# Weight strips of an encoder layer: the low half is made by VectorE alone, and GpSimd only issues DMAs

## The chip, the cores and the metric

The kernel runs on one core of one Trainium2 chip. The metric is the device time of one launch in microseconds (us). Engines are named as in the profile: PE is TensorE's matmuls, PEld its weight loads, DVE is VectorE, ACT is ScalarE, POOL is GpSimd, SP is SyncE, which only issues DMAs here. L92 is line 92 of the kernel.

## The reference

One layer over 2048 tokens of 1024 features, all float32: a gated short convolution, cross-attention into 256 memory tokens, and an expert-choice mixture of 16 experts, each with the 256 tokens that it likes best.

```
xn = rms_norm(h, norm_mix);  h = h + short_conv_mixer(xn, conv_w_in, conv_w, conv_w_out)
h = h + memory_cross_attention(rms_norm(h, norm_xattn), rms_norm(mem, norm_mem), w_q, w_kv, w_o)
# expert_choice_moe, on xn = rms_norm(h, norm_ffn)
probs = softmax(xn @ router);  aff, idx = top_k(probs.T, 256)
xe  = xn[idx]
hid = silu(xe @ w_gate) * (xe @ w_up)
h   = h.at[idx].add((hid @ w_down) * aff)
out = rms_norm(h, norm_final)
```

## The kernel before

**Strips.** TensorE multiplies float32 numbers as two halves: a high half, which is the number rounded to float32r, and a low half, which is what is left. Activations are split once. Weights come from HBM in strips of 128 partitions by 2048 columns (1 MB), 296 in all: 8 for the memory's keys and values, 48 for the convolution's input projection, 4 to 16 at a time for the other projections of the front part, and 12 for each of the 16 experts. There are two slots of each of `w_raw`, `w_hi` and `w_lo`, and strip g lives in slot g mod 2. A strip passes through five engines:

1. SP loads `w_raw` (`Strips.load`, L69 to L75), once both low halves of strip g-2 are made, since these were the last readers of that slot.
2. ACT makes `w_hi` (`split_hi`, L77 to L81), once the strip is loaded and PE is done with strip g-2 (semaphore `used`).
3. DVE makes columns 0 to 1535 of `w_lo` by a subtraction of `w_hi` from `w_raw` (`split_lo`, L86).
4. POOL makes columns 1536 to 2047 in the same way (`split_lo_pool`, L92).
5. PE waits for both counters (`ready`, L95 to L97) and multiplies.

```
 90          pool.wait_ge(self.hi_done, g + 1)
 96          pe.wait_ge(self.lo_vector, g + 3)
 97          pe.wait_ge(self.lo_pool, g + 3)
```

**Order.** Each engine's program is written out by hand, and each engine works strictly in that order. So a strip's split stands at a place in ACT's, DVE's and POOL's programs, among their other work. In one expert (L1525 and after for DVE) a step f of four takes two strips, 2f and 2f+1 (gate and up). When PE is done with strip 2f+1, ACT copies two PSUM banks (L1386), makes `w_hi` of strip 2f+3 (L81), computes silu (L1390), waits for DVE's product `hid` (L1539), rounds it (L1392), and goes on to `w_hi` of strip 2f+4. DVE adds the banks (L1531), makes `w_lo` of strip 2f+3, then `hid` (L1539), its low half (L1541), and then `w_lo` of strip 2f+4. Strips 8 to 11 are the down projection. Between strips 7 and 8 PE turns the next expert's 256 rows (L1641). Strips 12 and 13 of an expert are strips 0 and 1 of the next.

**POOL's other work.** POOL also issues the DMAs that store results. In the expert loop, behind the splits of strips 2 to 13 of expert e, it copies two index columns (L1327, L1339), scatters expert e's result into the residual by two indirect DMAs with addition (L1336), and gathers expert e+2's rows by two more (L1303). Only then does it come to its split of strip 2 of expert e+1.

**Selection.** Between the front part and the experts a search of 15 rounds finds each expert's 256 tokens (L1451 to L1512). `w_lo` of the first two strips stands in DVE's order there, at L1480 and L1503.

Of the kernel before, what the change touches and what calls it, by code (L numbers as in the profile page):

```python
# [21 lines left out]
F32 = mybir.dt.float32  # L22
# [20 lines left out]
E = 16  # L43
# [7 lines left out]
POOL_PART = 512  # L51
# [4 lines left out]
class Strips:  # L56
# [3 lines left out]

    def __init__(self, nc, ctx, name, raw, hi, lo):
        self.raw, self.hi, self.lo = raw, hi, lo
        self.loaded = [ctx.enter_context(nc.semaphore(f"{name}_strip_loaded{i}")) for i in range(2)]
        self.hi_done = ctx.enter_context(nc.semaphore(f"{name}_strip_hi"))
        self.lo_vector = ctx.enter_context(nc.semaphore(f"{name}_strip_lo_vector"))
        self.lo_pool = ctx.enter_context(nc.semaphore(f"{name}_strip_lo_pool"))
        self.used = ctx.enter_context(nc.semaphore(f"{name}_strip_used"))

    def load(self, sp, g, slot, source, blocks, spare=None):  # L69
        sp.wait_ge(self.lo_vector, g + 1)  # L70
        sp.wait_ge(self.lo_pool, g + 1)
        if spare is not None:
            apart(sp, spare)
        sp.dma_start(self.raw[:, slot, :].rearrange("p (k n) -> p k n", k=blocks), source).then_inc(
            self.loaded[slot], STEP)  # L75

    def split_hi(self, act, g, slot):  # L77

        act.wait_ge(self.loaded[slot], g * (STEP // 2) + (STEP - slot * STEP // 2))
        act.wait_ge(self.used, g + 1)  # L80
        act.activation(self.hi[:, slot, :], self.raw[:, slot, :], ACT.Copy).then_inc(self.hi_done, 1)  # L81

    def split_lo(self, dve, g, slot):
        dve.wait_ge(self.hi_done, g + 1)
# [10 lines left out]
    def ready(self, pe, g):  # L95
        pe.wait_ge(self.lo_vector, g + 3)
        pe.wait_ge(self.lo_pool, g + 3)  # L97

    def done(self, engine, g):
        engine.wait_ge(self.used, g + 3)  # L100

    def views(self, slot, blocks):
        return (self.hi[:, slot, :].rearrange("p (k n) -> p k n", k=blocks),
                self.lo[:, slot, :].rearrange("p (k n) -> p k n", k=blocks))

    def open(self, dve=None, pool=None, pe=None):
        if dve is not None:
            dve.sem_inc(self.lo_vector, 2)
        if pool is not None:
            pool.sem_inc(self.lo_pool, 2)  # L110
        if pe is not None:
            pe.sem_inc(self.used, 2)
# [26 lines left out]
def build(nc, x, mem, norm_mix, norm_xattn, norm_mem, norm_ffn, norm_final, conv_w_in, conv_w, conv_w_out,  # L139
# [76 lines left out]
    def front():  # L216
        pctx = ExitStack()
        sem = lambda name: pctx.enter_context(nc.semaphore(name))
        strips = Strips(nc, pctx, "front", w_raw, w_hi, w_lo)
# [49 lines left out]
        added = sem("at_added")  # L269
# [37 lines left out]
        with nc.Block() as block:  # L307
            @block.sync
            def _(sp):
# [3 lines left out]
                for g in range(CONV0):  # L313
                    half, kh = g // 2, g % 2
                    strips.load(sp, g, g % 2, kv[:, 4 * kh:4 * kh + 4, T * half:T * half + T], 4)
# [4 lines left out]
                def conv_tile(i, n, last):  # L320
                    for s in range(NS):
                        c, kh = COLUMNS[s // 2], s % 2
                        strips.load(sp, i * NS + (CONV0 + s), s % 2, w_in[:, 4 * kh:4 * kh + 4, c:c + T], 4)
# [14 lines left out]
                for s in range(4):  # L338
                    half, kh = s // 2, s % 2
                    strips.load(sp, ATT0 + s, s % 2, w_co[:, 4 * kh:4 * kh + 4, T * half:T * half + T], 4)  # L340

                def attend_tile(i, n, last):
                    for s in range(8 if last else NS):
                        w = (w_qv, w_ov, w_co)[s // 4]
                        half, kh = s // 2 % 2, s % 2
                        strips.load(sp, i * NS + (BODY0 + s), s % 2, w[:, 4 * kh:4 * kh + 4, T * half:T * half + T], 4)
# [13 lines left out]
            def _(pool):  # L360

                strips.open(pool=pool)
                pool.sem_inc(v_free, 1)
                pool.memset(ones[:, :], 1.0).then_inc(const_step, 1)
# [4 lines left out]
                for g in range(2):  # L369
                    strips.split_lo_pool(pool, g, g % 2)  # L370
# [11 lines left out]
                for g in range(2, CONV0 + 2):  # L382
                    strips.split_lo_pool(pool, g, g % 2)


                def conv_tile(i, n, last):
                    def split(s):
                        strips.split_lo_pool(pool, i * NS + (CONV0 + s), s % 2)

# [9 lines left out]
                    for s in range(2, 8):  # L399
                        split(s)  # L400
                    store(0)
                    split(8)
                    split(9)
                    release(0)
                    for s in range(10, 14):
                        split(s)
# [10 lines left out]
                for s in range(2, 6):  # L417
                    strips.split_lo_pool(pool, ATT0 + s, s % 2)

                def attend_tile(i, n, last):  # L420
                    def split(s):
                        if s < 8 or not last:
                            strips.split_lo_pool(pool, i * NS + (BODY0 + s), s % 2)

                    for s in range(2, 10):
                        split(s)
# [3 lines left out]
                    split(10)  # L430
# [3 lines left out]
                    split(11)  # L434
                    split(12)
# [3 lines left out]
                    split(13)  # L439
                    if not last:  # L440
# [4 lines left out]
                        pool.wait_ge(stored, i * 3 * STEP + 3 * STEP)  # L445
                tiles_loop(pool, attend_tile)

            @block.scalar
            def _(act):
# [11 lines left out]
                strips.split_hi(act, 1, 1)  # L461
# [30 lines left out]
                for half in range(4):  # L492
                    strips.split_hi(act, 2 * half + 2, 0)
                    strips.done(act, 2 * half + 1)
# [6 lines left out]
                    strips.split_hi(act, 2 * half + 3, 1)  # L501
# [10 lines left out]
                def conv_tile(i, n, last):  # L512
                    def split(s):
                        strips.split_hi(act, i * NS + (CONV0 + s), s % 2)

                    def read_c(half):
                        strips.done(act, i * NS + (CONV0 + 6 * half + 1))
# [53 lines left out]
                strips.split_hi(act, ATT0 + 2, 0)  # L571
                strips.split_hi(act, ATT0 + 3, 1)
                half_squares(0, 0, 1)
                strips.split_hi(act, ATT0 + 4, 0)
# [4 lines left out]
                strips.split_hi(act, ATT0 + 5, 1)  # L579

                def attend_tile(i, n, last):
                    def split(s):
                        if s < 8 or not last:
                            strips.split_hi(act, i * NS + (BODY0 + s), s % 2)

                    for half in range(2):
                        split(2 + 2 * half)
                        strips.done(act, i * NS + (BODY0 + 1 + 2 * half))
# [53 lines left out]
            def _(dve):  # L642
# [15 lines left out]
                strips.split_lo(dve, 1, 1)  # L658
# [22 lines left out]
                for half in range(4):  # L681
                    strips.split_lo(dve, 2 * half + 2, 0)
# [9 lines left out]
                    strips.split_lo(dve, 2 * half + 3, 1)  # L692
# [16 lines left out]
                def conv_tile(i, n, last):  # L709
                    chain = Chain(dve, chain_sem, i * PER + 6)  # L710

                    def split(s):
                        strips.split_lo(dve, i * NS + (CONV0 + s), s % 2)

                    def half_work(half):
# [4 lines left out]
                        strips.done(dve, i * NS + (CONV0 + 2 * f + 3))  # L720
# [18 lines left out]
                        strips.done(dve, i * NS + (CONV0 + 2 * f + 5))  # L739
# [67 lines left out]
                strips.split_lo(dve, ATT0 + 2, 0)  # L807
                strips.split_lo(dve, ATT0 + 3, 1)
                dve.wait_ge(at_x_loaded, STEP)
                strips.done(dve, ATT0 + 1)  # L810
                add_half(0, 0)
                strips.split_lo(dve, ATT0 + 4, 0)
                strips.done(dve, ATT0 + 3)
# [898 lines left out]
```

## Time and profile before

| what | us |
|---|---|
| median of three runs | 2724.91 |
| lowest and highest run | 2723.82, 2727.23 |
| span of the profiled execution, first to last instruction | 2727.1 |
| nearest of the three run times to that span | 2727.23 |
| POOL busy in it with its part of `w_lo` (L92, 296 times) | 748.8 |
| DVE busy in it with its part of `w_lo` (L86, 296 times) | 573.0 |

The profile's page has a row for each engine (busy time, share of the span, instructions), and 40 equal slices of the span with a digit for each engine. The trace behind it is asked by views: waits (who waited for whom, with total, count and longest), the timeline (each instruction with start, duration and, in brackets, the idle time before it and what ended that), windows (busy time by stretch, with the clock that TensorE was granted, where 1.00 is 2.4 GHz and 0.50 is 1.2 GHz), and DMAs from issue to landing. A matmul's duration is that of a pipelined instruction: from one start to the next is what it costs.

### The profile page before, as it was taken

The page shows a single profiled execution, that of the slowest core. Times are in us where ns is not written, and L with a number is a line of the kernel's source. Part 1 is how long each engine was busy: PE and PEld are TensorE (multiplying, and loading weights), DVE is VectorE, ACT ScalarE, POOL GpSimd, SP SyncE. Part 2 cuts the span into 40 slices and gives each one's busy share as a digit, 9 for nine tenths or more (in the row PEclk, how much of TensorE's full clock was granted, in tenths as well). Part 3 has the DMA queues.
Part 4 walks back from the last instruction along what each step waited for, and adds up shares of the span by engine and source line. Part 5 has one row for each costly group of instructions (what it writes and reads, how often), then busy time and mean ns, then how long its engine had stood idle before and what let it go on. Part 6 is the DMA issues. An engine that isn't in the chain of part 4 may idle for free.

```text
span 2727.1 us, 30972 instructions
## 1 busy us (share of the span) xinstructions
PE 2457.5 (90%) x12071; PEld 2054.6 (75%) x12071; DVE 1353.6 (50%) x1661; ACT 1028.2 (38%) x1239; POOL 874.9 (32%) x431
## 2 busy tenths in 40 slices
PE   6999999998999999999629999999999999999991
PEld 6888888876887888878517777778777777777771
DVE  4444444443444444454464555555555555555555
ACT  4322222222434434433214344444444444444442
POOL 3211112111121121121103554554445454454441
PEclk9999999999999999999858999999999999999996
DMA  6434343442233242241214565655656656655667
GB/s 197 137 108 139 109 139 109 139 139 93 93 137 142 78 170 94 93 140 50 106 52 142 186 200 185 200 185 174 196 185 200 194 191 199 200 168 184 187 217 263
DMA packets 259734, 416.97 MB, mean 153 GB/s; under 512 B 14833, under 2 KB 145937, under 8 KB 259649
## 3 DMA queue, kind: packets, MB, share of 16 engines
q1 hardware_dynamic: 235840, 353.98, 38.5%
q0 software_dynamic: 16384, 61.19, 7.8%
q10 hardware_dynamic: 7424, 0.61, 0.2%
q8 instruction: 60, 0.98, 0.2%
q14 instruction: 26, 0.20, 0.0%
HBM read 364.23 MB, written 51.53 MB: 152 GB/s over the span
## 4 chain that ended last, share of the span: by engine, by line
issue 24%; POOL 18%; PE 3%; DVE 3%; DMA 1%; ACT 1%; POOLq 0%; DVEq 0%; SPq 0%; ACTq 0%
POOL w_lo L92 15%; POOL residual L1336 2%; PE ps L1656 1%; DVE h L1453 1%; PE ps L1657 1%; ACT w_hi L81 0%; POOL h L1303 0%; POOL vin L1303 0%; DMA h<-residual,indices 0%; DMA residual<-xs,indices 0%; DMA w_raw<-in_moe_w_gate 0%; PE ps L1609 0%; PE ps L203 0%; PE ps L205 0%; PE ps L204 0%
## 5 line engine op out<-in xcount | busy, mean ns | idle before, releaser
L92 POOL TENSOR_TENSOR w_lo<-w_raw,w_hi 128x512 fp32r<-128x512 f32 x296 | 748.8, 2532 | 1661.9 <-ACT w_hi L81 1651.6
L86 DVE TENSOR_TENSOR w_lo<-w_raw,w_hi 128x1536 fp32r<-128x1536 f32 x296 | 573.0, 1936 | 826.9 <-ACT w_hi L81 825.5
L81 ACT ACTIVATE w_hi<-w_raw 128x2048 fp32r<-128x2048 f32 x296 | 567.1, 1916 | 789.0 <-PE ps L205 663.0
L1656 PE MATMUL ps<-act_lo,w_hi 128*128 128x512 f32 x1024 | 377.1, 410 | 37.7 <-POOL w_lo L92 36.9
L1656 PE MATMUL ps<-act_hi,w_hi 128*128 128x512 f32 x1024 | 379.7, 412 | 32.7 <-POOL w_lo L92 29.2
L203 PE MATMUL ps<-w_hi,q_hi 128*128 128x512 f32 x768 | 302.9, 394 | 20.0 <-POOL w_lo L92 13.2
L205 PE MATMUL ps<-w_hi,q_lo 128*128 128x512 f32 x768 | 300.1, 391 | 0.0
L204 PE MATMUL ps<-w_lo,q_hi 128*128 128x512 f32 x768 | 299.9, 391 | 0.0
L1657 PE MATMUL ps<-act_hi,w_lo 128*128 128x256 f32 x1024 | 294.0, 287 | 0.0
L1657 PE MATMUL ps<-act_lo,w_lo 128*128 128x256 f32 x1024 | 293.0, 286 | 0.0
L203 PE MATMUL ps<-act_hi,w_hi 128*128 128x512 f32 (+1 forms) x704 | 270.4, 384 | 11.2 <-DVE k_lo L686 4.3
L1656 PEld LDWEIGHTS ps<-act_lo,w_hi 128*128 128x128 f32 x1024 | 199.4, 195 | 95.2 <-issue 48.6
L205 PE MATMUL ps<-act_hi,w_lo 128*128 128x512 f32 (+1 forms) x704 | 269.6, 383 | 0.0
L204 PE MATMUL ps<-act_lo,w_hi 128*128 128x512 f32 (+1 forms) x704 | 269.4, 383 | 0.0
L1656 PEld LDWEIGHTS ps<-act_hi,w_hi 128*128 128x128 f32 x1024 | 200.4, 196 | 90.7 <-issue 43.8
L1657 PEld LDWEIGHTS ps<-act_hi,w_lo 128*128 128x128 f32 x1024 | 201.8, 197 | 0.0
L1657 PEld LDWEIGHTS ps<-act_lo,w_lo 128*128 128x128 f32 x1024 | 200.5, 196 | 0.0
L203 PEld LDWEIGHTS ps<-w_hi,q_hi 128*128 128x128 f32 x768 | 144.6, 188 | 58.6 <-issue 23.5
L205 PEld LDWEIGHTS ps<-w_hi,q_lo 128*128 128x128 f32 x768 | 144.7, 188 | 30.4
L204 PEld LDWEIGHTS ps<-w_lo,q_hi 128*128 128x128 f32 x768 | 144.6, 188 | 28.9
L203 PEld LDWEIGHTS ps<-act_hi,w_hi 128*128 128x128 f32 x704 | 134.3, 191 | 37.8 <-DVE k_lo L686 4.5
L205 PEld LDWEIGHTS ps<-act_hi,w_lo 128*128 128x128 f32 x704 | 134.3, 191 | 25.2
(251 smaller groups left out, 3349.1 us busy)
## 6 DMA issues: line engine op xcount, KB each, us to landing
w_raw<-in_moe_w_gate SPq DMA_DIRECT2D x64, 1024.0 KB, 5.2
w_raw<-in_moe_w_up SPq DMA_DIRECT2D x64, 1024.0 KB, 5.2
w_raw<-in_moe_w_down SPq DMA_DIRECT2D x64, 1024.0 KB, 5.1
w_raw<-in_conv_w_in SPq DMA_DIRECT2D x48, 1024.0 KB, 5.1
w_raw<-in_conv_w_out SPq DMA_DIRECT2D x16, 1024.0 KB, 5.1
w_raw<-in_xattn_w_q SPq DMA_DIRECT2D x16, 1024.0 KB, 5.1
w_raw<-in_xattn_w_o SPq DMA_DIRECT2D x16, 1024.0 KB, 5.2
h<-in_x SPq DMA_DIRECT2D x6, 2048.0 KB, 11.6
```

The source lines that it names most:

```text
L81: act.activation(self.hi[:, slot, :], self.raw[:, slot, :], ACT.Copy).then_inc(self.hi_done, 1)
L86: dve.tensor_tensor(self.lo[:, slot, 0:a], self.raw[:, slot, 0:a], self.hi[:, slot, 0:a].bitcast(F32), ALU.subtract).then_inc(self.lo_vect ...
L92: pool.tensor_tensor(self.lo[:, slot, a:], self.raw[:, slot, a:], self.hi[:, slot, a:].bitcast(F32), ALU.subtract).then_inc(self.lo_pool, 1)
L203: pe.matmul(o, lhs[0], rhs[0], start=first, stop=False)
L204: pe.matmul(o, lhs[0], rhs[1], start=False, stop=False)
L205: return pe.matmul(o, lhs[1], rhs[0], start=False, stop=last)
L1336: pool.indirect_dma_start(sum_d, bass.IndirectOffsetOnAxis(ap=scatter_index[n][:, c:c + 1], axis=0), y[n][:, c, :], None, compute_op=ALU.a ...
L1453: ins = dve.tensor_scalar(compared[:, j, :], by_expert, cand[:, j + 1:j + 2].bitcast(F32), None, ALU.is_ge, ALU.add, accum_out=count[:, j: ...
L1656: pe.matmul(o, hi[:, k, c], xt[n][:, k, :], start=k == 0, stop=False)
L1657: last = pe.matmul(o[:, 0:CAP], lo[:, k, c], xt[n][:, k, 0:CAP], start=False, stop=k == KB - 1)
```

## The change

`split_lo_pool`, its semaphore `lo_pool` and the constant `POOL_PART` are gone. `split_lo` subtracts all 2048 columns on DVE. `load` and `ready` wait for the one counter `lo_vector`. In POOL's program all calls of the split are gone, so that its DMAs and index copies stand next to one another. The slots are passed as lists, whose lengths (two, as before) stand where the number 2 stood; strip numbers are passed as a base and an offset. One semaphore is new: `r_free`, which POOL raises when the router's probabilities of a tile are stored, and for which DVE waits before it writes the next tile's logits into the same buffer.

```diff
-POOL_PART = 512
...
     def split_lo(self, dve, base, s):
         raw, split = s % self.raws, s % self.splits
         dve.wait_ge(self.hi_done, base + s + 1)
-        a = STRIP - POOL_PART
-        dve.tensor_tensor(self.lo[:, slot, 0:a], self.raw[:, slot, 0:a], self.hi[:, slot, 0:a].bitcast(F32),
+        dve.tensor_tensor(self.lo[split], self.raw[raw], self.hi[split].bitcast(F32),
                           ALU.subtract).then_inc(self.lo_vector, 1)
-    def split_lo_pool(self, pool, g, slot):
-        pool.wait_ge(self.hi_done, g + 1)
-        a = STRIP - POOL_PART
-        pool.tensor_tensor(self.lo[:, slot, a:], self.raw[:, slot, a:], self.hi[:, slot, a:].bitcast(F32),
-                           ALU.subtract).then_inc(self.lo_pool, 1)
...
     def load(self, sp, base, s, source, blocks, spare=None):
         sp.wait_ge(self.lo_vector, base + s + 1)
-        sp.wait_ge(self.lo_pool, g + 1)
...
     def ready(self, pe, base, s):
         pe.wait_ge(self.lo_vector, base + s + 1 + self.raws)
-        pe.wait_ge(self.lo_pool, g + 3)
...
                     def read_logits():
                         dve.wait_ge(logits_turned, i + 1)
+                        dve.wait_ge(r_free, i + 1)
...
                 def expert(e, n, steps, fills, has_next, has_second):
-                    for s in range(2, NS + 2 if has_next else NS):
-                        strips.split_lo_pool(pool, e * NS + s, s % 2)
-                        if s == 6 and not has_next:
-                            pool.wait_ge(scattered, E * CB * STEP)
-                            pool.sem_inc(summed, 1)
+                    if not has_next:
+                        pool.wait_ge(scattered, E * CB * STEP)
+                        pool.sem_inc(summed, 1)
                     pool.tensor_copy(scatter_index[n], index[:, bass.ds(e * CB, CB)]).then_inc(index_step, 1)
                     pool.wait_ge(index_step, steps + 1)
                     pool.wait_ge(freed, fills)
```

POOL's program at the end of an even expert of the loop, before: the last of twelve splits, the scatter, the gather of the expert after next.

```order
L92 TENSOR_TENSOR w_lo<-w_raw,w_hi 128x512 [waits back_strip_hi]
L1327 ISA
L1327 COPY indices<-index 128x2
L1328 REGISTER_ALU
L1329 ISA [waits index_step]
L1330 ISA [waits ex_freed]
L1336 DMA residual<-xs,indices 2048x1024 [waits scattered]
```

The same place in the changed kernel, where L1291 to L1300 are what L1327 to L1336 were.

```order
L1291 COPY indices<-index 128x2
L1292 REGISTER_ALU
L1293 ISA [waits index_step]
L1294 ISA [waits ex_freed]
L1300 DMA residual<-xs,indices 2048x1024 [waits scattered]
L1300 DMA residual<-xs,indices 2048x1024
L1303 ISA
L1303 COPY indices<-index 128x2
L1272 DMA h<-normed_rows,indices 128x1040 [waits index_step]
L1272 DMA h<-normed_rows,indices 128x1040
```

What moved: nothing of a strip stands ahead of the scatter or behind the gather any more; what the scatter waits for is `ex_freed`, DVE's count, in which expert e's result stands.

DVE's program in the first step f of an even expert, before:

```order
L86 TENSOR_TENSOR w_lo<-w_raw,w_hi 128x1536 [waits back_strip_hi]
L1534 ISA
L1535 REGISTER_ALU [waits silu_done]
L1537 ISA [waits ex_freed]
L1537 COPY stat<-h 128x2
L1539 TENSOR_TENSOR vin<-h,vin 128x512
L1541 TENSOR_TENSOR q_lo<-vin,q_hi 128x2x256 [waits hid_hi_done]
```

The same place in the changed kernel:

```order
L87 TENSOR_TENSOR w_lo<-w_raw,w_hi 128x2048 [waits back_strip_hi]
L1497 ISA
L1498 REGISTER_ALU [waits silu_done]
L1500 ISA [waits ex_freed]
L1500 COPY stat<-h 128x2
L1502 TENSOR_TENSOR vin<-h,vin 128x512
L1504 TENSOR_TENSOR q_lo<-vin,q_hi 128x2x256 [waits hid_hi_done]
```

What moved: nothing in the order; the subtraction is 2048 columns wide where it was 1536.

## Rows read from the trace of the kernel before

**Rows 1.** The page, part 1: busy us, share of the span, instructions.
```profile
PE 2457.5 (90%) x12071; PEld 2054.6 (75%) x12071; DVE 1353.6 (50%) x1661; ACT 1028.2 (38%) x1239; POOL 874.9 (32%) x431
```

**Rows 2.** Windows, front part and experts: PE, PEld, DVE, ACT, POOL busy, clock, DMA.
```profile
0.00:1353.00 1353.00, 1287.91 (x6112) 1072.63 (x6112) 603.61 (x783) 453.14 (x682) 265.14 (x137) 0.98 0.35 120
1440.00:2598.00 1158.00, 1079.10 (x5522) 906.92 (x5523) 622.76 (x523) 510.08 (x463) 560.57 (x263) 0.97 0.59 187
```

**Rows 3.** PE's waits over the whole span: total us, times, longest.
```profile
PE ps L1656 <- POOL w_lo L92: 66.1, 40, 4.4
PE ps L203 <- POOL w_lo L92: 13.2, 14, 1.0
PE ps L203 <- DVE w_lo L86: 3.2, 2, 2.4
```

**Rows 4.** Timeline, end of expert 4 and strips 2 and 3 of expert 5.
```profile
1829.18 1.61 POOL L1336 DMA_INDIRECT residual<-xs,indices  x1 [1.00 <-POOL indices L1327]
1830.83 1.76 DVE L86 TENSOR_TENSOR w_lo<-w_raw,w_hi 128x1536 fp32r<-128x1536 f32 x1 [3.93 <-ACT w_hi L81]
...
1837.34 4.15 DVE L86 TENSOR_TENSOR w_lo<-w_raw,w_hi 128x1536 fp32r<-128x1536 f32 x1 [1.00 <-ACT w_hi L81]
1837.39 2.48 POOL L92 TENSOR_TENSOR w_lo<-w_raw,w_hi 128x512 fp32r<-128x512 f32 x2
1838.80 0.77 PE L1656 MATMUL ps<-act_lo,w_hi 128*128 128x512 f32 x1 [4.41 <-POOL w_lo L92]
```

**Rows 5.** Windows: the 5.9 us of PE's work after that wait.
```profile
1838.80:1844.70 5.90, 5.90 (x18) 5.03 (x19) 4.06 (x4) 0.63 (x1) 1.07 (x1) 0.50 1.03 365
```

**Rows 6.** Timeline, strips 5 and 6 of expert 5.
```profile
1855.83 1.76 DVE L86 TENSOR_TENSOR w_lo<-w_raw,w_hi 128x1536 fp32r<-128x1536 f32 x1 [1.00 <-ACT w_hi L81]
1855.87 2.85 POOL L92 TENSOR_TENSOR w_lo<-w_raw,w_hi 128x512 fp32r<-128x512 f32 x1 [3.66 <-ACT w_hi L81]
1857.50 1.78 DVE L1539 TENSOR_TENSOR vin<-h,vin 128x512 f32<-128x512 f32 x1
...
1858.87 0.47 PE L1656 MATMUL ps<-act_lo,w_hi 128*128 128x512 f32 x1 [0.46 <-POOL w_lo L92]
...
1859.85 1.91 ACT L81 ACTIVATE w_hi<-w_raw 128x2048 fp32r<-128x2048 f32 x1
...
1861.84 2.87 POOL L92 TENSOR_TENSOR w_lo<-w_raw,w_hi 128x512 fp32r<-128x512 f32 x1 [3.11 <-ACT w_hi L81]
```

**Rows 7.** Groups of instructions, shapes apart: count, busy us, mean ns, idle before.
```profile
L1541 DVE TENSOR_TENSOR q_lo<-vin,q_hi 128x512 fp32r<-128x512 f32 x64 | 44.3, 693 | 44.7 <-ACT q_hi L1392 44.7
```

**Rows 8.** Timeline, PE: first matmuls of strips 3, 4, 10 and 11; transposes.
```profile
1847.16 0.40 PE L1656 MATMUL ps<-act_lo,w_hi 128*128 128x512 f32 x1
...
1852.71 0.40 PE L1656 MATMUL ps<-act_lo,w_hi 128*128 128x512 f32 x1
...
1876.51 1.91 PE L1641 MATMUL ps<-ident,h 128*128 128x128 f32 x16
...
1890.45 0.47 PE L203 MATMUL ps<-w_hi,q_hi 128*128 128x512 f32 x1 [0.90 <-POOL w_lo L92]
...
1895.98 0.39 PE L203 MATMUL ps<-w_hi,q_hi 128*128 128x512 f32 x1
```

**Rows 9.** Timeline, PE: strip 1 of expert 0, strips 0 and 2 of expert 15.
```profile
1448.03 0.40 PE L1656 MATMUL ps<-act_hi,w_hi 128*128 128x512 f32 x1
...
2597.72 0.40 PE L1656 MATMUL ps<-act_lo,w_hi 128*128 128x512 f32 x1
...
2610.13 0.47 PE L1656 MATMUL ps<-act_lo,w_hi 128*128 128x512 f32 x1 [1.16 <-POOL w_lo L92]
```

**Rows 10.** Timeline, selection: DVE's second split.
```profile
1411.69 1.75 DVE L86 TENSOR_TENSOR w_lo<-w_raw,w_hi 128x1536 fp32r<-128x1536 f32 x1
```

**Rows 11.** DMA issues of the whole span: count, KB each, median us to landing.
```profile
w_raw<-in_moe_w_gate SPq DMA_DIRECT2D x64, 1024.0 KB, 5.2
```

**Rows 12.** The same, of DMAs issued at 1838.5 to 1842.
```profile
w_raw<-in_moe_w_gate SPq DMA_DIRECT2D x1, 1024.0 KB, 7.1
```

More of the change, by code:

```diff
@@ L107, in open, with ready, done, views @@
+    def ready(self, pe, base, s):
+        pe.wait_ge(self.lo_vector, base + s + 1 + self.raws)
+    def done(self, engine, base, s):
+        engine.wait_ge(self.used, base + s + 1 + self.splits)
+    def views(self, s, blocks):
+        split = s % self.splits
+        return (self.hi[split].rearrange("p (k n) -> p k n", k=blocks),
+                self.lo[split].rearrange("p (k n) -> p k n", k=blocks))
+    def open(self, dve=None, pe=None):
         if dve is not None:
-            dve.sem_inc(self.lo_vector, 2)
@@ L218, in front @@
         sem = lambda name: pctx.enter_context(nc.semaphore(name))
-        strips = Strips(nc, pctx, "front", w_raw, w_hi, w_lo)
+        strips = Strips(nc, pctx, "front", [w_raw[:, i, :] for i in range(2)], [w_hi[:, i, :] for i in range(2)],
+                        [w_lo[:, i, :] for i in range(2)])
         NS = 12
@@ L314, in _ @@
                     half, kh = g // 2, g % 2
-                    strips.load(sp, g, g % 2, kv[:, 4 * kh:4 * kh + 4, T * half:T * half + T], 4)
+                    strips.load(sp, 0, g, kv[:, 4 * kh:4 * kh + 4, T * half:T * half + T], 4)
                     if g == 3:
@@ L339, in _ @@
                     half, kh = s // 2, s % 2
-                    strips.load(sp, ATT0 + s, s % 2, w_co[:, 4 * kh:4 * kh + 4, T * half:T * half + T], 4)
+                    strips.load(sp, 0, ATT0 + s, w_co[:, 4 * kh:4 * kh + 4, T * half:T * half + T], 4)
                 def attend_tile(i, n, last):
@@ L345, in attend_tile @@
                         half, kh = s // 2 % 2, s % 2
[L346 removed]
+                        strips.load(sp, i * NS, BODY0 + s, w[:, 4 * kh:4 * kh + 4, T * half:T * half + T], 4)
                         if s == 3 and not last:
@@ L492, in _ @@
                 for half in range(4):
-                    strips.split_hi(act, 2 * half + 2, 0)
-                    strips.done(act, 2 * half + 1)
+                    strips.split_hi(act, 0, 2 * half + 2)
+                    strips.done(act, 0, 2 * half + 1)
                     if half < 2:
@@ L681, in _ @@
                 for half in range(4):
-                    strips.split_lo(dve, 2 * half + 2, 0)
+                    strips.split_lo(dve, 0, 2 * half + 2)
                     dve.wait_ge(kv_hi, KB + half + 1)
@@ L965, in _, with columns @@
                 turn_x(1)
-                def columns(group, first, pair, wait_data):
+                def columns(group, base, first, pair, wait_data):
                     for kh in range(2):
-                        strips.ready(pe, first + kh)
-                        hi, lo = strips.views(kh, 4)
+                        strips.ready(pe, base, first + kh)
+                        hi, lo = strips.views(first + kh, 4)
                         for m in range(4):
@@ L1022, in turn_rows, with rows_out @@
                         ins.then_inc(turned, 1)
-                def rows_out(first, pair, half, wait_data):
+                def rows_out(base, first, pair, half, wait_data):
                     for kh in range(2):
-                        strips.ready(pe, first + kh)
-                        hi, lo = strips.views(kh, 4)
+                        strips.ready(pe, base, first + kh)
+                        hi, lo = strips.views(first + kh, 4)
                         for t in range(TB):
@@ L1060, in attend_tile @@
                             pe.wait_ge(n1_lo, i * KB + KB)
-                        columns(half, first + 2 * half, (act_hi, act_lo),
+                        columns(half, base, first + 2 * half, (act_hi, act_lo),
                                 (lambda kk: pe.wait_ge(n1_lo, i * KB + (kk + 1))) if half == 0 else None)
@@ L1134, in back @@
         sem = lambda name: pctx.enter_context(nc.semaphore(name))
-        strips = Strips(nc, pctx, "back", w_raw, w_hi, w_lo)
+        strips = Strips(nc, pctx, "back", [w_raw[:, i, :] for i in range(2)], [w_hi[:, i, :] for i in range(2)],
+                        [w_lo[:, i, :] for i in range(2)])
         BITS = 30
@@ L1252, in load @@
                         blocks = 4
-                    strips.load(sp, g, s % 2, source, blocks, spare)
+                    strips.load(sp, e * NS, at, source, blocks, spare)
                 for s in range(4):
@@ L1304, in gather @@
                             ap=gather_index[n][:, c:c + 1], axis=0)).then_inc(gathered[n], STEP)
-                for n in range(2):
-                    strips.split_lo_pool(pool, n, n)
                 pool.wait_ge(rows_written, (3 * TILES - 1) * STEP)
@@ L1558, in expert @@
                     for half in range(2):
-                        strips.done(dve, e * NS + 10 + half)
+                        strips.done(dve, e * NS, 10 + half)
                         for c in range(CB):
```

161 lines of the change are left out of this document (65 added, 96 removed).

## The prediction

> **What bounds the kernel now.** The page's first part comes first [rows 1]: PE is busy for 90% of the span, DVE for half, POOL for a third. A share is a mean over stages, so windows come next [rows 2]. PE is busy for 1288 of 1353 us in the front part and for 1079 of 1158 us while the experts run; DVE is busy for 54% there, POOL for 48%. So PE sets the pace, and a change of another engine is worth what it gives or takes of PE's idle time, and of PE's clock behind it. PE's waits tell whose that is [rows 3]: 66.1 + 13.2 = 79.3 us are put down to POOL's part of the low half, 3.2 us to DVE's.
>
> The timeline shows two kinds of such waits. The first is at the end of each expert [rows 4]. DVE makes its part of strip 2 of the next expert from 1830.83 to 1832.59. POOL's part stands in its program behind the scatter (begun at 1829.18) and the gather, and comes at 1837.39. PE has been idle for 4.41 us when it goes on at 1838.80. And it goes on at half speed: for the next 5.9 us the granted clock is 0.50, which is 1.2 GHz [rows 5]. That is a second loss of about half of such a stretch. The second kind is small and inside an expert [rows 6]: DVE's part of strip 5 lasts from 1855.83 to 1857.59, POOL's from 1855.87 to 1858.72, and PE starts on the strip at 1858.87, 0.15 us behind POOL's end.
>
> **The change, part by part.** *DVE's wider instruction.* A DVE subtraction out of SBUF takes 0.69 us for 512 columns [rows 7] and 1.76 us for 1536 [rows 4], so 1.07 us for each 1024 columns, and 1.76 + 0.53 = 2.29 us for 2048. That is 0.53 us more per strip, 296 x 0.53 = 157 us of DVE over the span. There is no row for 2048 columns in this form; two rows of the same form bound it well.
>
> *POOL's part goes.* It takes 2.85 us for 512 columns, but most of that is a wait: DVE's product L1539, 512 columns wide like L1541, lasts 1.78 instead of 0.69 us right behind DVE's part [rows 6, 7], and ends 0.56 us behind POOL's end. So the parts run one after the other: POOL's 1.1 us begin when DVE's 1.76 us end, and then DVE waits for POOL. With DVE alone the strip is ready at 1855.83 + 2.29 = 1858.12 instead of 1858.72, 0.60 us earlier, although DVE's instruction is longer; and the product ends at 1858.12 + 0.69 = 1858.81 instead of 1859.28, 0.47 us earlier.
>
> The Trainium skill, "Perfetto Trace Analysis", section "Optimizing Scalar/DVE Operations", says the reverse of what this change does: where VectorE is not saturated but makes other engines wait, breaking instructions up may let the work complete sooner. By that rule the undivided subtraction would be ready 0.53 us later than two parts side by side, and four waited-for strips in each expert would lose some 4 x 15 x 0.53 = 32 us. By the rows the parts are not side by side, and the undivided one is sooner by 0.60 us; the rows decide here.
>
> *What PE gets inside an expert.* A gate or up strip with no wait takes PE 1852.71 - 1847.16 = 5.55 us, a down strip 1895.98 - 1890.45 = 5.53 us, the 16 transposes 1.9 us [rows 8]. Strip 5: PE is done with strip 4 at 1852.71 + 5.55 = 1858.26, and the strip is there at 1858.12 + 0.15 = 1858.27. That is a dead heat instead of 0.6 us lost. Strip 6: its high half starts behind the product's rounding, 0.47 us earlier, at 1859.38; with 1.91 for it, 0.03, 2.29 and 0.15 it is there at 1863.76, and PE is free at 1858.27 + 5.55 = 1863.82. No wait, where POOL's end [rows 6] gave one until 1864.86. Strip 10 waits for 0.90 us [rows 8] behind the same chain, which is shorter by 0.47 + 0.60 = 1.07 us: no wait.
>
> *What PE gets between experts.* Strip 2 of expert 5 is there at 1830.83 + 2.29 + 0.15 = 1833.27; PE was free at 1838.80 - 4.41 = 1834.39. So there is no wait and nothing for the clock to fall for. What is late next is strip 3: DVE's start at 1837.34 was set by PE's end of strip 1 and ACT's work, which stay; with 2.29 + 0.15 it is there at 1839.78, and PE is then free at 1834.4 + 5.55 = 1839.95.
>
> *One expert.* 8 x 5.55 + 1.9 + 4 x 5.53 = 68.4 us with no wait at all. I add 0.5 for the dead heats of strips 3, 5, 7 and a little slack, and take **68.9 us**. From strip 1 of expert 0 (1448.03) to strip 0 of expert 15 (2597.72) [rows 9] there are 14 whole experts and one without its first strip. Before: 1149.7 us. After: 14 x 68.9 + (68.9 - 5.55) = 1028.0 us. Gain 121.7 us, of which the waits for POOL are about half; the rest is the half clock and the ends of pipelines behind each wait. The last expert's strip 2 gives 1.2 more [rows 9].
>
> *What it costs.* In the selection nothing hides two splits that stand in DVE's chain [rows 10]: 2 x 0.53 = 1.1 us. The two in the set-up stand before PE's first weights: 0.5, bounded by 0 and 1.1. In the front part 104 strips give DVE 55 us more beside its 604 of 1353 [rows 2]. They are hidden by PE's work on the strip before; if that cover were gone each would cost 0.53. PE waited only 3.2 us for DVE's part in all [rows 3], two waits, so I take 0, bounded by 3 us gained (POOL's small waits there) and 5 lost. The wait for `r_free` ends with a store that has a whole tile's time: 0. POOL's earlier stores: 0, as nobody waits for them.
>
> *DMAs.* SP waits for one counter and issues each load 0.6 us earlier. The scatter and gather no longer stand behind POOL's splits and come some us earlier, beside the loads of strips 3 and 4. A load takes 5.2 us [rows 11], and 7.1 us when issued beside the gathers [rows 12]. Strip 4's load can go out at 1833.3, when strip 2's low half is made; at 7.1 us it lands at 1840.4. Its high half isn't due before strip 3's low half (1839.63), the product (0.69) and its rounding (0.6): 1840.9. So 0, with little to spare.
>
> *Sum.* -121.7 - 1.2 + 1.1 + 0.5 = -121.3 us on the profiled span of 2727.1 us, so 2605.8. The median run is 2.2 us below that span: **2604 us** forecast, 4.4% less.
>
> **The rivals.**
> *Loads become the wait.* For: the margin of strip 4 is 0.5 us, and scatters and gathers slow a load by 1.9 us. The Trainium skill, "Trainium Kernel Development and Optimization", section "Key Constraints", says that DMAs from the SP, ACT and POOL queues all run on the same 16 engines and interleave; the trace agrees, 7.1 against 5.2 us [rows 11, 12]. Against: by the sum above even 7.1 us is in time. One or two loads late by 1.9 us at each of 14 ends of experts cost 27 to 53 us: 2631 to 2657.
> *The wait at the end of an expert stays.* DVE's wider instruction might be held up by POOL's scatter and gather as it was by POOL's two splits, when it lasted 4.15 us [rows 4]. Then only the waits inside an expert go, 0.6 + 0.5 + 0.5 + 0.9, about 2.5 us in each: 37 us, 2688. Against: the instruction at 1830.83 took its plain 1.76 us while the scatter ran.
> *DVE becomes the bound, and the kernel is slower.* DVE works in order, and what POOL did beside it is now in its queue. The point from which this decides is when DVE's work for an expert passes PE's 68.4 us. With nothing hidden, 157 us go onto the path and the 79 us of waits for POOL come off: 2725 + 78 = 2803. The skill's page "Perfetto Trace Analysis", same section, gives the condition: offloading, even to GpSimd, may make sense if VectorE is saturated. Against: 623 us busy in the experts, and 95 more for 179 strips, are 718 of about 1037 us: 69%, in which the waits for POOL are still counted.
>
> **How the numbers follow.** Chances: the forecast 0.74, late loads 0.17, the wait stays 0.05, DVE the bound 0.04. The range of the forecast alone: 68.4 us per expert, 3 us from the front part and no cost in the selection give 2592; 69.4 us and 5 lost in the front give 2616. The range for 8 in 10 goes down to 2590 and up to 2640, through the first half of the late loads. A measurement of this kernel tells some 0.2% (5 us) from no change. The first three cases are all faster by more; of the last I give 0.03 to slower and 0.01 to no change. Faster 0.96.
>
> **What would show it.** Right: PE's waits have no large row for a low half; the first matmuls of strips 1, 2, 3 at the end of an expert stand 5.55 us apart with the clock at 1.00; L1502 lasts 0.69 us always; DVE's subtraction lasts 2.29 us; the same strip of neighbouring experts is 69 us apart. Wrong: PE waits for L87 at strips 3, 5 or 7 by more than 0.2 us (the dead heats are lost), ACT waits for `w_raw` at strips 3 to 5 (late loads), or subtractions of 3 us and more (held up by POOL).

## The result and the profile after

The changed kernel takes 2654.72 us (median of 4 runs, 2649.75 to 2660.58), against 2724.36 us of the kernel before (4 runs): a ratio of 0.974, with a 95% interval of 0.9722 to 0.9757. That is 2.6% less, where 4.4% was forecast, and it lies outside the range of 2590 to 2640. The profiled execution is the fastest of the four, with a span of 2648.0 us.

The page's first part shows what the change did to the engines [rows 1]: POOL has lost 712 us and 296 instructions, DVE has only 29 us more.

```profile
PE 2422.5 (91%) x12070; PEld 2035.2 (77%) x12071; DVE 1382.9 (52%) x1661; ACT 1030.8 (39%) x1239; POOL 163.1 (6%) x135
```

The groups of DVE's instructions, shapes apart (count, busy us, mean ns, idle time before), show the wide subtraction and the product that had been held up to 1.78 us [rows 6]:

```profile
L87 DVE TENSOR_TENSOR w_lo<-w_raw,w_hi 128x2048 fp32r<-128x2048 f32 x296 | 678.2, 2291 | 776.8 <-ACT w_hi L82 775.4 <-DVE stat L711 1.1 <-DVE h L1441 0.2
...
L1502 DVE TENSOR_TENSOR vin<-h,vin 128x512 f32<-128x512 f32 x64 | 43.8, 684 | 0.0
```

The subtraction lasts 2.29 us, as worked out; the product is back at 0.68 us everywhere. By the forecast's 296 x 0.53 the wider instruction costs DVE 157 us; as DVE is only 29 us busier, about 128 us of that came back, 52.5 of them in the product (96.3 us before, 43.8 now).

PE's waits from 1500 to 2610 us (total us, times, longest) answer to [rows 3]:

```profile
PE ps L1619 <- DVE w_lo L87: 36.4, 14, 3.2
PE ps L1619 <- DVE xs L1524: 4.3, 15, 0.3
```

The waits for POOL, 79 us in all, are gone, those inside an expert among them. But there is a new large row for a low half: 14 waits, one for each whole expert, of 2.6 us on average. The timeline of expert 5 says which strip it is. It has POOL's four DMAs, SP's load, and then ACT, DVE and PE (start, duration, what; in brackets the idle time before and its releaser):

```profile
1800.29 3.38 POOL L1300 DMA_INDIRECT residual<-xs,indices  x1 [61.45 <-DVE xs L1524]
1803.97 1.59 POOL L1300 DMA_INDIRECT residual<-xs,indices  x1 [0.30 <-issue]
...
1806.59 2.59 POOL L1272 DMA_INDIRECT h<-normed_rows,indices  x1 [0.83 <-POOL indices L1303]
...
1808.55 0.37 SPq L74 DMA_DIRECT2D w_raw<-in_moe_w_gate  x1
...
1809.48 0.97 POOL L1272 DMA_INDIRECT h<-normed_rows,indices  x1 [0.30 <-issue]
...
1819.06 1.92 ACT L82 ACTIVATE w_hi<-w_raw 128x2048 fp32r<-128x2048 f32 x1 [2.91 <-DMA w_raw<-in_moe_w_gate]
...
1821.00 2.29 DVE L87 TENSOR_TENSOR w_lo<-w_raw,w_hi 128x2048 fp32r<-128x2048 f32 x1 [4.14 <-ACT w_hi L82]
...
1823.35 0.50 PE L1619 MATMUL ps<-act_lo,w_hi 128*128 128x512 f32 x1 [2.58 <-DVE w_lo L87]
```

Read from the bottom: PE waits 2.58 us for DVE's low half of strip 4, DVE for ACT's high half, and ACT for the load, which is a DMA. The row of PE names DVE, but DVE had been idle for 4.14 us. The load went out at 1808.55, between the second scatter and the second gather. The DMA issues of that moment (KB each, us to landing) show how it fared [rows 11, 12]:

```profile
w_raw<-in_moe_w_gate SPq DMA_DIRECT2D x1, 1024.0 KB, 10.4
```

The window of the load's time (its last three numbers are the granted clock, the DMA share and GB/s):

```profile
1808.55:1818.96 10.41, 10.41 (x61) 9.09 (x60) 4.94 (x6) 4.04 (x5) 1.79 (x3) 1.00 1.05 314
```

It took 10.4 us, with all 16 DMA engines busy throughout. In 6 of the 14 whole experts the clock falls behind this wait, as it did behind the old one [rows 5]; here in expert 3, 0.50 being 1.2 GHz:

```profile
1679.20:1682.60 3.40, 3.40 (x13) 2.92 (x12) 2.84 (x3) 0.64 (x2) 0.00 (x0) 0.50 0.94 301
```

From PE's first matmuls in the timelines, meaned over experts 1 to 14: the us from one strip's start to the next (s11-0 is from strip 11 to the next expert's strip 0), the whole expert, and the us from issue to landing of three strips' loads. The first two rows are the two kernels; the experiments below follow. Times are medians of the runs.

```
                         s1-2  s2-3  s3-4  s4-5  s5-6  s7-8  s11-0  expert  load4 load6 load8   run
before                   9.68  7.68  5.75  6.08  5.94  7.56   5.47   77.40   7.17  5.17  5.08  2724.4
changed                  5.58  5.59  8.41  6.36  5.59  7.41   5.89   72.65  10.48  5.22  5.08  2654.7
no scatter, no gather    5.56  5.56  5.67  5.65  5.66  7.39   5.89   69.25   5.08  5.15  4.95  2607.5
gathers late             5.60  5.60  5.74  5.69  5.64  7.40   5.89   69.43   7.73  5.20  6.39  2608.3
scatters, gathers late   5.60  5.59  5.63  5.62  5.66 10.07   5.89   72.50   5.09  5.27 10.81  2647.7
four raw buffers         5.57  5.57  5.67  5.65  5.66  7.39   5.89   69.26   5.08 10.42  5.13  2607.9
first wait dropped       5.65  5.66  8.67  6.99  5.61  7.40   5.44   73.22  10.84  5.11  4.98  2658.7
gathers late + dropped   5.65  5.66  6.08  5.75  5.68  7.39   5.44   69.49   8.26  5.45  6.55  2607.9
four raw + dropped       5.65  5.66  5.65  5.65  5.66  7.39   5.44   68.91   5.31 11.04  5.19  2602.7
no scatter               5.60  5.60  5.66  5.65  5.66  7.40   5.89   69.35   5.29  5.31  5.06  2606.5
before, POOL reordered   5.67  6.10  6.03  5.97  7.10  7.50   5.47   73.26   5.83  7.90  5.19  2665.2
```

The steps s1-2 and s2-3, where the old wait and its half clock were, are down to 5.58 us as forecast. What came in their place stands at s3-4 (2.8 us over the others) and s4-5 (0.7).

### The profile page after: what moved, and what is told of

Read it like the earlier page. It is cut to its first block and busy times, and to the rows that moved or that the text cites. A ratio compares the mean times of both kernels' runs of the same rounds, so it can differ in the third digit from the quotient of the medians.

```text
span 2648.0 us, 30094 instructions
## 1 busy us (share of the span) xinstructions
PE 2422.5 (91%) x12070; PEld 2035.2 (77%) x12071; DVE 1382.9 (52%) x1661; ACT 1030.8 (39%) x1239; POOL 163.1 (6%) x135
## 5 line engine op out<-in xcount | busy, mean ns | idle before, releaser
L87 DVE TENSOR_TENSOR w_lo<-w_raw,w_hi 128x2048 fp32r<-128x2048 f32 x296 | 678.2, 2291 | 776.8 <-ACT w_hi L82 775.4
L1619 PE MATMUL ps<-act_hi,w_hi 128*128 128x512 f32 x1024 | 366.7, 402 | 21.9 <-DVE w_lo L87 17.3
L1619 PE MATMUL ps<-act_lo,w_hi 128*128 128x512 f32 x1024 | 366.2, 402 | 21.4 <-DVE w_lo L87 19.1
L1619 PEld LDWEIGHTS ps<-act_hi,w_hi 128*128 128x128 f32 x1024 | 194.5, 190 | 74.5 <-DVE w_lo L87 16.9
L1619 PEld LDWEIGHTS ps<-act_lo,w_hi 128*128 128x128 f32 x1024 | 195.0, 190 | 73.0 <-DVE w_lo L87 21.3
L1620 PEld LDWEIGHTS ps<-act_hi,w_lo 128*128 128x128 f32 x1024 | 195.6, 191 | 0.0
L196 PEld LDWEIGHTS ps<-act_hi,w_hi 128*128 128x128 f32 x704 | 134.0, 190 | 35.3 <-DVE act_lo L630 4.1
L198 PEld LDWEIGHTS ps<-act_hi,w_lo 128*128 128x128 f32 x704 | 134.0, 190 | 25.1
L197 PEld LDWEIGHTS ps<-act_lo,w_hi 128*128 128x128 f32 x704 | 134.0, 190 | 24.9
```

The lines of the kernel that those rows point to most:

```text
L87: dve.tensor_tensor(self.lo[split], self.raw[raw], self.hi[split].bitcast(F32), ALU.subtract).then_inc(self.lo_vector, 1)
L196: pe.matmul(o, lhs[0], rhs[0], start=first, stop=False)
L197: pe.matmul(o, lhs[0], rhs[1], start=False, stop=False)
L198: return pe.matmul(o, lhs[1], rhs[0], start=False, stop=last)
L1619: pe.matmul(o, hi[:, k, c], xt[n][:, k, :], start=k == 0, stop=False)
L1620: last = pe.matmul(o[:, 0:CAP], lo[:, k, c], xt[n][:, k, 0:CAP], start=False, stop=k == KB - 1)
```

## The experiments

In all but the last the edit is to the changed kernel. The theory is a **collision**: strip 4's load now runs beside the scatters and gathers, which lengthen it. The first rival is a **chain**: strip 4 is late because of the order of work on ACT and DVE at an expert's end, whatever the transfers do. The second is **bandwidth**: loads, scatters and gathers do not fit into 69 us at all. The experiments ran on three chips, on which the kernel before took 2724.4, 2727.8 and 2723.7 us; each ratio is to the kernel before on the same chip.

**The traffic taken out.** This kernel leaves out the gathers and scatters of the loop over the experts; DMAs of 1 KB raise their semaphores.

```diff
...
-                    for c in range(CB):
+                    for c in range(CB if has_second else 0):
+                        pool.dma_start(primed[:, 2 + 2 * n + c, :], row_d[0:16, 0:16]).then_inc(scattered, STEP)
+                    for c in range(0 if has_second else CB):
                         pool.indirect_dma_start(sum_d, bass.IndirectOffsetOnAxis(ap=scatter_index[n][:, c:c + 1], axis=0),
...
-                        gather(n)
+                        gather(n, False)
```

> Leaves out work: inside the loop over the experts the rows are neither gathered nor scattered (DMAs of 16 x 64 bytes stand in their places and raise the same semaphores). Collision theory (the scatters and gathers, which now run beside strip 4's load, lengthen it from 5.1 to 10.4 us, and PE waits 2.85 us at strip 4 with up to 1.6 us of half clock behind it): strip 4's load takes 5.0 to 5.5 us, the step from strip 3 to strip 4 falls from 8.41 to 5.5-5.7 us and the one after it from 6.36 to 5.6 us, an expert from 72.65 to 69.0 us, the run to 2595-2610 us. Chain theory (strip 4 is late because its high and low halves queue behind the work at the boundary on ACT and DVE, whatever the transfers do): the step stays above 7.5 us and the run at 2645-2661 us.

2607.47 us (2606.61 to 2610.71), ratio 0.9573 (0.9558 to 0.9587). The load takes 5.1 us and PE has no wait for a low half of over 0.2 us. The window of strip 4's load in one of the experts shows the DMA engines busy for 0.64 of the time, instead of all of it:

```profile
1867.45:1872.51 5.06, 5.06 (x31) 4.42 (x30) 2.39 (x3) 4.00 (x4) 0.00 (x0) 1.00 0.64 207
```

The chain theory is out: ACT's and DVE's work is all there, and strip 4 is in time.

**The gathers later.**

```diff
                     if has_second:
+                        pool.wait_ge(strips.lo_vector, e * NS + 20)
                         pool.tensor_copy(gather_index[n], index[:, bass.ds(e * CB + 2 * CB, CB)]).then_inc(index_step, 1)
```

> GpSimd issues the two gathers only when the low half of the next expert's strip 5 is made, about 20 us later than now. Collision theory: only the scatters are left beside strip 4's load, for some 5 us of it; the load takes 7 to 8 us, the wait at strip 4 falls below 0.7 us, the gathers then lengthen the loads of strips 8 or 9, whose wait lies partly behind the transposes; an expert takes 69.3-70.5 us, the run 2603-2625 us. Chain theory: no change, 2645-2661 us. If the scatters alone make the load late, the step at strip 4 stays above 7.5 us and the run above 2635 us.

2608.30 us (2606.30 to 2609.33), ratio 0.9571 (0.9556 to 0.9585), with all the work done. Strip 4's load still has the scatters beside it and takes 7.7 us; PE no longer waits for it. The gathers now cost strip 8's load 1.3 us, which nobody notices. So the transfers need not be fewer, only not all at once: a load of 7.7 us costs PE 0.07 us, one of 10.5 us 2.7 us. The last expert of the changed kernel says the same with no edit: nothing is gathered beside its strip 4, the load takes 7.7 us, and the step s3-4 is 5.65 us.

**Scatters and gathers later, still together.**

```diff
+                    if has_second:
+                        pool.wait_ge(strips.lo_vector, e * NS + 20)
                     pool.sem_inc(y_free, 1)
...
                     if has_second:
+                        pool.wait_ge(strips.lo_vector, e * NS + 21)
                         pool.tensor_copy(gather_index[n], index[:, bass.ds(e * CB + 2 * CB, CB)]).then_inc(index_step, 1)
```

> GpSimd issues the scatters only when the low half of the next expert's strip 5 is made and the gathers when that of strip 6 is: all four still one behind the other as in the changed kernel, but some 20 us later. Collision theory: strip 4 is on time (step 5.6-5.8 us), and the load issued while all four are in flight, that of strip 7 or 8, takes 9-10.5 us in its place; as strip 8 has 1.9 us of transposes ahead of it, PE waits 0.5 to 2 us there; an expert takes 69.7-71.5 us, the run 2613-2640 us. Place theory (the boundary itself, where the scatters meet y, makes them harmful, and elsewhere they cost nothing): no load over 8 us, an expert at 69.3 us, the run 2604-2610 us. Chain theory: strip 4 as late as ever, 2645-2661 us.

2647.71 us (2639.78 to 2656.43), ratio 0.972 (0.969 to 0.9749). The wait has moved with the traffic: strip 4 is in time, strip 8's load takes 10.8 us and step s7-8 grows by 2.7 us. The time is above the 2640 given: the load takes longer than the 9 to 10.5 us expected, and PE waits for more than strip 8's low half. ACT's row and PE's in the timeline of one expert:

```profile
1846.61 1.92 ACT L82 ACTIVATE w_hi<-w_raw 128x2048 fp32r<-128x2048 f32 x1 [3.89 <-DMA w_raw<-in_moe_w_down]
...
1851.67 0.49 PE L196 MATMUL ps<-w_hi,q_hi 128*128 128x512 f32 x1 [2.42 <-DVE vin L1497]
```

PE's releaser is now a sum, L1497: PE waits for it before the down projection, and DVE makes it, in some 0.65 us, behind strip 8's subtraction. Again the chain ends at the load. The place theory, by which the transfers hurt only at an expert's end, is out.

**More lead for the loads.** Two more buffers for raw strips; the attention's keys and values, no longer needed, give up their memory.

```diff
...
+        w_more = pctx.enter_context(nc.sbuf_tensor("w_more", [P, 2, STRIP], F32))
-        strips = Strips(nc, pctx, "back", [w_raw[:, i, :] for i in range(2)], [w_hi[:, i, :] for i in range(2)],
+        strips = Strips(nc, pctx, "back", [t[:, i, :] for t in (w_raw, w_more) for i in range(2)], [w_hi[:, i, :] for i in range(2)],
                         [w_lo[:, i, :] for i in range(2)])
```

> Four buffers in place of two for raw strips in the experts' part (in the memory that the attention's keys and values had), so that each load is issued two strips (11 us) earlier. Collision theory: a load may take 10.4 us and still land in time; no wait at strip 4 and none elsewhere, an expert takes 69.0-69.4 us, the run 2595-2612 us. Bandwidth theory (12 MB of strips and the scattered and gathered rows together don't fit into 69 us of the DMA engines, so that any lead is eaten up): the wait only moves, to strips 5 to 9, and the run stays above 2635 us. Chain theory: no change, 2645-2661 us.

2607.89 us (2606.26 to 2609.67), ratio 0.9569 (0.9554 to 0.9583). The collision is as large as ever, but it now meets strip 6's load, issued two strips ahead. That load in the DMA issues:

```profile
w_more<-in_moe_w_gate SPq DMA_DIRECT2D x1, 1024.0 KB, 10.6
```

It lands in time, and no step shows it. So the bandwidth theory is out too: the DMA engines have room over an expert as a whole (from 1500 to 2500 us their share is 0.67 in this run); what lacked was lead.

**The 0.4 us ahead of strip 0.** PE's second row of waits above is for y, the expert's weighted result (`xs` in the rows), which DVE makes behind the subtraction of the next expert's strip 0. Strip 0's matmuls write other banks than y is read from, so the wait can be replaced by one for the turned rows alone.

```diff
-                        pe.wait_ge(freed, e * NF + f + 1)
+                        if f > 0:
+                            pe.wait_ge(freed, e * NF + f + 1)
...
+                    if has_next:
+                        pe.wait_ge(freed, e * NF + NF)
```

> PE no longer waits for the first half of y before strip 0 of the next expert (that strip needs only the low half of the turned rows, which is made long before); it waits at the expert's end for those instead. If PE's 0.29 us ahead of strip 0 is y, which DVE makes behind the wider subtraction of strip 12: the step from strip 11 to strip 0 falls from 5.89 to 5.5 us, and the run by 15 x 0.4 = 6 us against the changed kernel. Rival: strip 4's load lands when the scatters let it, so PE waits there for longer by what it gained: the step falls as said and the run stays within 2 us of the changed kernel's.

2658.73 us (2654.12 to 2663.49), ratio 0.9754 (0.9740 to 0.9767): no gain. It is 4.0 us above the changed kernel, where the rival allowed 2, but the two intervals overlap. The step s11-0 fell from 5.89 to 5.44 us as said; s3-4 took back 0.26 us and s4-5 0.63, as the clock fell to 0.50 behind the wait in 11 of the 14 experts instead of 6. PE's waits for L87 went up from 36.4 us to

```profile
PE ps L1620 <- DVE w_lo L87: 40.3, 15, 3.2
```

The rival's mechanism held. The load of strip 4 follows PE's start (by 10.4 us in both kernels), the scatters follow y (the first is issued 2.55 us behind PE's start instead of 2.1), so PE's earlier start only pushes the load further into the traffic (10.84 us).

**The two cures with it.** The same edit on top of the late gathers, and on top of the four buffers:

> The late gathers and the dropped wait for y in one kernel. With no late load after strip 0 to take it back, the 0.4 us per expert of the dropped wait should now stay: the step from strip 11 to strip 0 at 5.45 us, an expert at 69.0 us, the run 6 us below that with the late gathers alone (2608.3), at 2600-2605 us. Rival: PE, 0.4 us earlier, waits elsewhere for it (strip 4, whose load still has the scatters beside it): 2606-2609 us.

2607.85 us (2604.38 to 2609.93), ratio 0.9561 (0.9548 to 0.9574). The rival again, and the 2600 to 2605 us expected were missed: the load goes from 7.7 to 8.3 us, past its margin, and s3-4 from 5.74 to 6.08 us.

> Four raw buffers and the dropped wait for y in one kernel. Each load lands 10 us ahead of its use, so nothing after strip 0 can take the 0.4 us back: an expert at 68.8-69.0 us, the run 2600-2604 us against 2607.9 with four buffers alone. Rival: strip 1 or 2 waits for the y that is still made first on DVE, and the run stays at 2606-2609 us.

2602.65 us (2599.04 to 2606.16), ratio 0.9542 (0.9529 to 0.9555). With lead for every load most of the 0.4 us stays: 68.91 us per expert instead of 69.26. The intervals of the two ratios just touch, so the gain over the four buffers alone rests on the steps more than on the times. This is the fastest version found, and beats both kernels.

**Scatters left out alone.** This kernel leaves out the scatters of the loop.

> Leaves out work: inside the loop the rows are gathered, where the changed kernel does it in time, but not scattered (DMAs of 16 x 64 bytes stand in their places). If the gathers beside it are what lengthens strip 4's load (with them put later it took 7.5 us, with scatters and gathers 10.4 us): with the gathers alone, issued some 4 us earlier for want of the scatters ahead of them, the load takes 6 to 8 us and PE waits under 0.7 us at strip 4; an expert takes 69.2-70 us, the run 2605-2620 us. If each of them alone were enough, the load would stay near 10 us and the run above 2635 us.

2606.45 us (one run). It says less than it was meant to: with no scatters ahead of them the gathers were issued at 1860.71 and 1862.02 and landed by 1868.46, strip 4's load went out at 1866.22 and took 5.1 us. They hardly met, so this run doesn't show what gathers alone cost a load. The nearest figure is the kernel before's 7.1 us [rows 12], beside the gathers alone.

**POOL's quarter kept, its queue reordered.** In the kernel before, the four DMAs were put one by one behind the splits of strips 2, 3, 4 and 5.

```diff
...
                     for c in range(CB):
+                        if has_next:
+                            strips.split_lo_pool(pool, e * NS + (NS + 2 + c), c)
                         pool.indirect_dma_start(sum_d, bass.IndirectOffsetOnAxis(ap=scatter_index[n][:, c:c + 1], axis=0),
...
-                        gather(n)
+                    if has_next:
+                        for c in range(CB):
+                            strips.split_lo_pool(pool, e * NS + (NS + 4 + c), c)
+                            if has_second:
+                                gather(n, [c])
```

> The kernel before, GpSimd still making a quarter of each low half, with its queue written in another order at the boundary: each of the two scatters and two gathers is issued alone behind one split, those of the next expert's strips 2, 3, 4 and 5, and no longer all four ahead of the split of strip 2. Queue theory (the 4.1 us at strip 2 and the 2.1 us of half clock behind it were GpSimd's split queued behind four DMAs' descriptors, and the change gains by clearing that queue, whoever makes the quarter): the step from strip 1 to strip 2 falls from 9.68 to 5.6-6.0 us, the next from 7.68 to 5.6-6.0 us, nothing as long comes after; an expert takes 71-72.5 us in place of 77.4, the run 2640-2660 us. Rival: one descriptor program of 1.6 to 3.4 us ahead of each split is still too much, 0.5 to 2 us of wait come at each of four strips, and the run stays above 2680 us.

2665.21 us (2660.45 to 2670.87), ratio 0.9769 (0.9754 to 0.9784). The step s1-2 falls to 5.67 us with POOL still making its quarter, so the old wait was the order of POOL's queue. The time is 5 us above the range expected: POOL's small waits stay, and s5-6 takes 7.10 us. The trace tells whether that one is strip 6's load or POOL's queue:

```profile
1840.13 1.92 ACT L81 ACTIVATE w_hi<-w_raw 128x2048 fp32r<-128x2048 f32 x1 [2.01 <-DMA w_raw<-in_moe_w_gate]
```

It is the load (7.9 us on average): in 13 of the 14 experts ACT waits for it and begins strip 6's high half 0.1 us or less behind its landing, and POOL then waits for ACT. So the collision is here too, at another strip. An expert takes 73.26 us, close to the 72.65 of the change.

## Why the prediction was wrong

*POOL's part and DVE's wider instruction: right.* 2.29 us for the subtraction, 0.68 us for the product, and no waits at strips 5, 6 and 10. In the kernel before, the two parts did not run side by side. The Trainium skill's rule for breaking instructions up ("Perfetto Trace Analysis", "Optimizing Scalar/DVE Operations"), which spoke against the change, did not decide here.

*The wait between experts and its half clock: right.* Steps s1-2 and s2-3 are 5.58 and 5.59 us, strip 3 is in time (5.6).

*The DMAs: wrong, and this is the step that failed.* The price of strip 4's load was taken from one row, 7.1 us beside the gathers [rows 12], and gave "0, with little to spare". What stood around that price held. The forecast had the load go out at 1833.3, 10.2 us after PE's start of strip 0 (1823.1); it goes out 10.4 us after it (1808.55 against 1798.19). The margin was 1840.9 - 1833.3 = 7.6 us; the runs put it about there, with 0.07 us lost at 7.7 us and 0.4 us at 8.3. But the load takes 10.4 us, and 10.4 - 7.6 = 2.8 us is the wait by this sum; PE's row has 2.6 on average, and the step grew by 2.76. The row of 7.1 us was read at another moment. In the kernel before, this load goes out only when POOL's part of strip 2 is made:

```profile
1838.91 0.37 SPq L74 DMA_DIRECT2D w_raw<-in_moe_w_gate  x1
```

By then the scatters had landed (at 1836.35 and 1838.83), and only the gathers were in flight. At 1833.3, where the forecast put the load, both scatters of the same trace were still in flight. So it is the load that moved into the traffic, more than the traffic to the load. Counted from PE's start of strip 0, over experts 1 to 14, the load goes out at 10.4 us instead of 15.5. POOL issues the first scatter at 2.1 us instead of 6.2, but the four transfers land from 12.8 to 19.2 us, where it was 13.0 to 19.0. The prediction said that they come "some us earlier, beside the loads of strips 3 and 4", and yet did not price a load beside all four.

*The sum.* From strip 1 of expert 0 to strip 0 of expert 15 the gain is 1149.7 - 1080.6 = 69.0 us where 121.7 was forecast. Against the version with neither wait (68.91 us per expert, the forecast's 68.9), the changed kernel loses per expert 2.76 at strip 4, 0.71 in the step behind it (the half clock in 6 of the 14 experts) and 0.45 at strip 0, less 0.2 elsewhere: 3.74 us, times 14 the 52 us that are missing.

*Strip 0: missed.* The 0.45 us is work that the change moves: DVE's subtraction of the next strip 0, longer by 0.53 us, stands ahead of y in DVE's program, and PE waits for y. The forecast named DVE's queue as a rival, but did not ask what waits behind the split of the next expert's strip 0.

*The last expert: too small.* From the start of its strip 0 to that of strip 11 it took 68.5 us and now takes 63.8; 1.2 us was forecast, as only strip 2's wait was counted and not the waits inside.

*The front part, the set-up and the selection: not contradicted.* Strip 0 of expert 0 starts at 1439.82 us before and at 1435.33 in the changed kernel's profile. But five experiments with the same front part start it between 1438.05 and 1440.19, and another at 1435.22. So a change of some 5 us from run to run hides the 0 of the front part and the 1.6 us of the two others; the profiled execution may owe some of its place as the fastest of the four to this.

*The rivals.* Late loads had a chance of 0.17 and 2631 to 2657 us, and this is what happened, by the mechanism that the rival names. Its price, one or two loads late by 1.9 us, was one load late by 2.8 us with the clock behind it in 6 of 14 experts. The rule it named ("Trainium Kernel Development and Optimization", "Key Constraints") is borne out: POOL's DMAs lengthen SP's, and queues of their own don't keep them apart. The forecast of 2604 us is nearly what four buffers and the dropped wait give, 2602.65.

## What to carry to other kernels

Whoever takes away a wait moves every transfer that stood behind it, and each can come out beside other traffic: here a load went out 5 us earlier, while two scatters and two gathers were in flight. Price a transfer beside the ones that will be in flight at its new moment; a row read at its old moment has other neighbours. Where the margin (0.5 us here) is smaller than the step from two neighbours to four (7.1 to 10.4 us), take the late case as the forecast. A late load is cured by more lead or by moving traffic to where loads have margin, and an edit that only lets PE start earlier is lost until that is done.

## What the runs showed of the hardware

DVE's subtraction of two operands in SBUF holds up POOL's issue of an indirect DMA when it is already running. In the changed kernel one L87 begins at 1799.89:

```profile
1799.89 2.29 DVE L87 TENSOR_TENSOR w_lo<-w_raw,w_hi 128x2048 fp32r<-128x2048 f32 x1 [0.51 <-ACT w_hi L82]
```

The scatter that POOL begins at 1800.29 takes 3.38 us, which is 1.89 us of overlap and 1.49 of its own; the next one, with DVE idle, takes 1.59. The same holds for the gathers (2.59 and 0.97), and over the experts: all 15 scatters begun inside a running L87 took 3.4 to 3.5 us, the 15 begun with DVE idle 1.6. DVE's instruction keeps its 2.29 us. In the kernel before, a scatter begun at 1831.10 beside a subtraction begun at 1830.83 took 2.94 us; one begun at 1909.53, ahead of a subtraction begun at 1909.85 (which took 1.81 us), took 1.59:

```profile
1831.10 2.94 POOL L1336 DMA_INDIRECT residual<-xs,indices  x1 [0.30 <-issue]
...
1909.53 1.59 POOL L1336 DMA_INDIRECT residual<-xs,indices  x1 [0.30 <-issue]
```

The Trainium skill ("SBUF — State Buffer", "Who interferes with whom") lets the order of issue decide who blocks, and these rows agree. It also infers that a `tensor_tensor` leaves the making of descriptors alone; here the rows say otherwise, at least for indirect DMAs, whose indices stand in SBUF in this kernel. A sum with one operand in PSUM did not hold them up: gathers that overlap L1531 in the kernel before took 0.96 to 1.02 us, like the others there. Which of the DMA's reads or writes is held up, no run here shows.
